# Local keys and values for 192 rows instead of 256, the nearer 64 in plain fp32

## The diff under test

The bkv block makes the upper token tile (128 rows) as before. The 64 nearer rows of the tile below it are made in plain fp32: x_near holds their x (acts_hi + acts_lo, added once by VectorE at step 24.5), and for each weight tile `near_keys` multiplies it by the raw weights, the value columns into partitions 0 to 63 of a bank and the key columns into 64 to 127, at four and a quarter tiles ahead of the tile's place. VectorE writes w_lo over the raw weights, so its split waits for this. The row scale of these 64 rows is applied by rstd1_low. Logits, softmax and bias tables of group B are 192 wide instead of 256.

```diff
-B_KEYS = 256
+B_KEYS = 3 * CHUNK
+B_TILES = ((2, CHUNK), (3, P))
+NEAR_BANK = 7
...
+    put(24.5, ("xnear",))
+    for j in range(PAIRS):
+        i = TILE_NO["bkv", j]
+        put(i - AHEAD - 0.25, ("near", i))
...
+                    if key_rows(b, t) < P:
+
+                        act.wait_ge(near_done, PAIRS)
+                        copy(nat[0:CHUNK, t, 0:256], bank[NEAR_BANK][CHUNK:, 0:256])
+                        copy(v_b[0:CHUNK, t - 2, :], bank[NEAR_BANK][0:CHUNK, 0:256], in_evac, rstd1_low[0:CHUNK])
+                        continue
...
             elif kind == "split":
                 i = step[1]
                 dve.wait_ge(hi_ready, i + 1)
+                if IN_ORDER[i][0] == BLOCK["bkv"]:
+
+                    dve.wait_ge(near_done, IN_ORDER[i][1] + 1)
...
+            elif kind == "xnear":
+                dve.wait_ge(x_ready, KT)
+                v.tensor_tensor(x_near[:].rearrange("p (h k) r -> p h k r", h=2), wide(acts_hi[:, :, TT - 2, :, CHUNK:]), wide(acts_lo[:, :, TT - 2, :, CHUNK:]),
+                                ALU.add).then_inc(x_rows_ready, 1)
...
+        def near_keys(i):
+
+            j, half = IN_ORDER[i][1], BLK // 2
+            loaded(i, 0)
+            if j == 0:
+                pe.wait_ge(x_rows_ready, 1)
+                fresh(NEAR_BANK)
+                acc_emptied[NEAR_BANK] = (in_evac, tiles_evacuated(BLOCK["bkv"], 0))
+            for k in range(2):
+                for n, cols in enumerate((slice(half, BLK), slice(0, half))):
+                    ins = nc.tensor.matmul(bank[NEAR_BANK][CHUNK * n:CHUNK * (n + 1), 0:half], x_near[:, 2 * j + k, :], w_raw[slot_of[i]][:, k, cols],
+                                           start=j == k == 0, stop=j == PAIRS - 1 and k == 1)
+            ins.then_inc(near_done, 1)
+
+        def own_keys(i, part, j):
+
+            if part % 2:
+                return
+            if part == 0:
+                pe.wait_ge(lo_ready, i + 1)
+            k, t, first, last = part // 2, TT - 1, j == 0, j == PAIRS - 1
+            if first and k == 0:
+                fresh(t)
+                acc_emptied[t] = (in_evac, tiles_evacuated(BLOCK["bkv"], 1))
+            ins = three(bank[t][:], quarter(acts_hi, t, 2 * j + k), quarter(acts_lo, t, 2 * j + k), w_hi[:, i % HI_RING, k, :],
+                        w_lo[slot_of[i]][:, k, :], first and k == 0, last and k == 1)
+            if k:
+                ins.then_inc(pair_done, 1)
```

More of the change, by code:

```diff
@@ L47 @@
 HEADS = D // HD
-COLUMNS = 229
+COLUMNS = 230
 SUPER = D_FF // BLK
@@ L384, in trunk_kernel @@
     ss_x, mean_sq, rstd1, rstd1q, iw = column(4), column(32), column(4), column(2), column(8)
+    rstd1_low = column(1)
     k_ss, k_rstd, q_ss, q_rstd = column(32), column(32), column(8), column(8)
@@ L463, in trunk_kernel @@
     kT_a = tensor("kT_a", [4, SEQ], F32, keys_at)
+    x_near = tensor("x_near", [KT, CHUNK], F32, keys_at + 8192)
     MIXED_X_AT = keys_at + 8192 + TT * 4 * ROWS * 4
@@ L582, in trunk_kernel @@
     par_loaded, lam_loaded, table_loaded = sem("par_loaded"), sem("lam_loaded"), sem("table_loaded")
-    masks_loaded, resid_loaded, halo_loaded = sem("masks_loaded"), sem("resid_loaded"), sem("halo_loaded")
+    masks_loaded, x_rows_loaded = sem("masks_loaded"), sem("x_rows_loaded")
     bias_stored, stored = sem("bias_stored"), sem("stored")
@@ L599, in trunk_kernel @@
     k_rstd_ready, k_normed, k_turned = sem("k_rstd_ready"), sem("k_normed"), sem("k_turned")
+    near_done = sem("near_done")
     q_rstd_ready, q_normed, q_turned = sem("q_rstd_ready"), sem("q_normed"), sem("q_turned")
@@ L610, in trunk_kernel @@
     oT_ready = sem("oT_ready")
-    xq_ready, pad_ready, q_squared, q_copied = sem("xq_ready"), sem("pad_ready"), sem("q_squared"), sem("q_copied")
+    x_rows_ready, pad_ready, q_squared, q_copied = sem("x_rows_ready"), sem("pad_ready"), sem("q_squared"), sem("q_copied")
     halo_copied, halo_ready, halo_squared, halo_x2_ready, halo_summed = (sem("halo_copied"), sem("halo_ready"), sem("halo_squared"),
@@ L658, in over, with key_rows @@
         return ap.rearrange("p (n a) -> p n a", a=1).to_broadcast([ap.shape[0], n, size])
+    def key_rows(b, t):
+        return dict(B_TILES)[t] if b == BLOCK["bkv"] else P
     def norm_source(step):
@@ L665, in norm_source @@
             return natq[0:ROWS, 0:g * w], (g, w), q_ss[0:ROWS, 0:g]
-        return nat[:, step[2], 0:g * w], (g, w), k_ss[:, step[2] * g:(step[2] + 1) * g]
+        rows = slice(0, key_rows(b, step[2]))
+        return nat[rows, step[2], 0:g * w], (g, w), k_ss[rows, step[2] * g:(step[2] + 1) * g]
     def every_head(rows, heads, size):
@@ L855, in _ @@
                                                    ALU.mult, ALU.subtract))
-                else:
-                    linked(nc.gpsimd.memset(dst[:, :, 0:near - s0], -HIDDEN))
                 pool.wait_ge(bias_loaded[table_no], 16)
@@ L867, in _ @@
                 pool.wait_ge(pair_done, MIX_END)
-                pool.dma_start(resid[0:OWN, :], xq[0:OWN, :]).then_inc(resid_loaded, 16)
+                pool.dma_start(resid[0:OWN, :], xq[0:OWN, :]).then_inc(x_rows_loaded, 16)
                 pool.wait_ge(q_turned, len(q_norms))
                 for c in range(COLS):
-                    pool.dma_start(x_halo[HALO * c:HALO * (c + 1), :], xq[OWN:, c * BLK:(c + 1) * BLK]).then_inc(halo_loaded, 16)
+                    pool.dma_start(x_halo[HALO * c:HALO * (c + 1), :], xq[OWN:, c * BLK:(c + 1) * BLK]).then_inc(x_rows_loaded, 16)
                 pool.dma_start(conv_par[:], conv_in).then_inc(conv_loaded, 16)
@@ L973, in _ @@
                     act.wait_ge(squares_used, norm_no[step])
-                nc.scalar.activation(squares[0:src.shape[0], 0:g * w], src, ACT.Square,
-                                     scale=rstd1q[0:ROWS, 0:1] if kind == "qnorm" else 1.0).then_inc(squares_ready, 1)
+                scale = rstd1q[0:ROWS, 0:1] if kind == "qnorm" else rstd1_low[0:CHUNK] if src.shape[0] < P else 1.0
+                nc.scalar.activation(squares[0:src.shape[0], 0:g * w], src, ACT.Square, scale=scale).then_inc(squares_ready, 1)
             elif kind == "kturn":
@@ L1026, in _ @@
                     act.wait_ge(shared_full, uses[("mix", 1)][0][2])
+                if group_of(HEAD_ORDER[m]) == "b":
+                    for k, (_, keys) in enumerate(B_TILES):
+                        copy(mixed[g - 2][0:keys, k, m % 4, :], heads4(shared)[0:keys, k, :], pT_ready if k else None)
+                    continue
                 for k in range(0, kts, 2):
-                    copy(mixed[k // 2 if g == 1 else g - 2][:, :, m % 4, :], heads4(shared)[:, k:k + 2, :], pT_ready if k == kts - 2 else None)
+                    copy(mixed[k // 2][:, :, m % 4, :], heads4(shared)[:, k:k + 2, :], pT_ready if k == kts - 2 else None)
             elif kind == "probs":
@@ L1147, in _ @@
                 own = slice(P - ROWS, P)
-                v.tensor_tensor(xq_own[:, :, ::-1].rearrange("p (h k) r -> p h k r", h=2), wide(acts_hi[:, :, TT - 1, :, own]), wide(acts_lo[:, :, TT - 1, :, own]), ALU.add).then_inc(xq_ready, 1)
+                v.tensor_tensor(xq_own[:, :, ::-1].rearrange("p (h k) r -> p h k r", h=2), wide(acts_hi[:, :, TT - 1, :, own]), wide(acts_lo[:, :, TT - 1, :, own]), ALU.add).then_inc(x_rows_ready, 1)
             elif kind == "bias_copy":
@@ L1172, in _ @@
                 dve.wait_ge(shared_full, shared_value)
+                v.tensor_copy(rstd1_low[0:CHUNK], rstd1[CHUNK:, TT - 2:TT - 1])
                 v.tensor_copy(rstd1q[0:ROWS, :], bank[shared][0:ROWS, 0:2]).then_inc(rstd1q_ready, 1)
@@ L1190, in _ @@
                 dve.wait_ge(k_rstd_ready, k_norms.index(b) + 1)
-                view = nat[:, t, 0:g * w].rearrange("p (g w) -> p g w", g=g)
-                v.tensor_tensor(view, view, over(k_rstd[:, t * g:(t + 1) * g], g, w), ALU.mult).then_inc(k_normed, 1)
+                rows = slice(0, key_rows(b, t))
+                view, rstd = nat[rows, t, 0:g * w].rearrange("p (g w) -> p g w", g=g), over(k_rstd[rows, t * g:(t + 1) * g], g, w)
+                if key_rows(b, t) < P:
+                    v.scalar_tensor_tensor(view, view, rstd1_low[0:CHUNK], rstd, ALU.mult, ALU.mult).then_inc(k_normed, 1)
+                else:
+                    v.tensor_tensor(view, view, rstd, ALU.mult).then_inc(k_normed, 1)
             elif kind == "qscale":
@@ L1324, in _ @@
                 if c == 0:
-                    dve.wait_ge(resid_loaded, 16)
+                    dve.wait_ge(x_rows_loaded, 16 * (COLS + 1))
                 cols, acc = resid[0:OWN, c * BLK:(c + 1) * BLK], bank[OUT_BANKS[c]]
@@ L1331, in _ @@
                 dve.wait_ge(pair_done, UP_AT)
-                dve.wait_ge(halo_loaded, 16 * COLS)
+                dve.wait_ge(x_rows_loaded, 16 * (COLS + 1))
                 edge = x_halo[0:COLS * HALO, :]
@@ L1493, in mm @@
                     if j == 0 and k == 0:
-                        pe.wait_ge(xq_ready, 1)
+                        pe.wait_ge(x_rows_ready, 2)
```

(27 more changed lines are left out.)

## What the kernel has to compute

```python
h = rms_norm(x, norm1_g)                                  # (512, 2048)
proj = h @ w_in                                           # split: aq ak av | bq bk bv | cq ck cv ciq cik ciw
bq = rms_norm(bq.reshape(B, L, 8, 128), b_q_norm)         # 8 query heads
bk = rms_norm(bk.reshape(B, L, 2, 128), b_k_norm)         # 2 key/value heads
ob = sliding_window_attention(bq, bk, bv, bias_b, sinks)  # a chunk of 64 queries sees its own chunk and the one before
x = x + concat(oa, ob, oc) @ w_out
x = x + (gelu(causal_dwconv(g)) * u) @ w_down             # g, u = split(rms_norm(x) @ w_up)
```

## Where the time went without the edit

| what | value |
|---|---|
| median of 3 timed runs | 671.45 us |
| span of the profiled execution, slowest core | 670.5 us |
| spans of the eight cores | 662.8 to 670.5 us |
| TensorE busy | 628.4 us, 94% |
| VectorE, ScalarE, GpSimd busy | 181.4, 163.2, 54.8 us |
| read from HBM | 201.65 MB |
| share of the chain that ended last | TensorE 80%, DMA 14% |
| DMA share 109 to 131, 131 to 150, 150 to 205, 205 to 250, 250 to 572 us | 0.54, 0.86, 0.99 to 1.00, 0.80, 0.99 to 1.00 |
| TensorE busy in 205 to 250 us | 43.51 of 45 us |

### Profiler output for the unedited kernel

The page is one execution under the profiler, slowest core; times in us unless marked ns, Lnnn a source line. Parts: engine busy times, 40 slices in busy tenths (PEclk is TensorE's granted clock), DMA queues, the critical chain, the costliest instruction groups (busy, mean ns, idle before and its releaser), DMA issues.

```text
span 670.5 us, 7573 instructions; the slowest of 8 cores (662.8 to 670.5 us)
## 1 busy us (share of the span) xinstructions
PE 628.4 (94%) x3020; PEld 324.2 (48%) x3020; DVE 181.4 (27%) x404; ACT 163.2 (24%) x334; POOL 54.8 (8%) x87
## 2 busy tenths in 40 slices
PE   4999999999999999999999999999999999866676
PEld 3877678787988993223333333333333333211111
DVE  2764879735336420022110110011011101000000
ACT  5866732522235440001210111011101110000000
POOL 2000000172613020000000000000000000000000
PEclk9999999999999999999999999999999999999899
DMA  7999945689999599999999999999999999999992
GB/s 206 295 300 333 325 168 190 209 264 303 317 322 317 181 275 322 339 332 332 313 343 324 340 331 335 336 338 328 335 333 333 337 341 328 331 339 335 340 321 101
DMA packets 40909, 202.72 MB, mean 302 GB/s; under 512 B 4848, under 2 KB 11776, under 8 KB 22122
## 3 DMA queue, kind: packets, MB, share of 16 engines
q1 hardware_dynamic: 40170, 200.66, 90.8%
q0 software_dynamic: 704, 1.58, 1.1%
HBM read 201.65 MB, written 0.57 MB: 302 GB/s over the span
## 4 chain that ended last, share of the span: by engine, by line
PE 80%; DMA 14%; DVE 3%; ACT 2%; issue 1%; SPq 0%; ACTq 0%
PE bank L1558 23%; PE bank L1424 15%; DMA w_two<-in_w_down 13%; PE bank L1409 7%; PE bank L1498 6%; PE bank L1410 6%; PE bank L1411 6%; PE bank L1431 5%; PE bank L1440 2%; PE bank L1465 2%; PE bank L1735 2%; PE bank L1687 2%; PE bank L1581 1%; DVE w_lo L1143 1%; DMA w_raw<-in_w_ckv 1%; ACT w_hi L892 1%
## 5 line engine op out<-in xcount | busy, mean ns | idle before, releaser
L1558 PE MATMUL bank<-w_two,x2T 128*66 128x512 f32 x320 | 140.0, 594 | 0.0
L1424 PE MATMUL bank<-w_two,gated 128*64 128x512 f32 x296 | 71.3, 611 | 25.5 <-DMA w_two<-in_w_down 25.4
L1558 PEld LDWEIGHTS bank<-w_two,x2T 128*66 128x66 f32 x320 | 43.4, 138 | 94.6 <-issue 94.6
L1380 DVE SCALAR_TENSOR_TENSOR conv<-bank,conv_par,conv 128x64 f32<-128x64 f32 x88 | 18.9, 277 | 217.2 <-ACT conv L1090 216.8
L1409 PE MATMUL bank<-w_hi,acts_hi 128*128 128x512 f32 (+2 forms) x192 | 73.1, 381 | 2.0 <-DVE w_lo L1143 1.9
L1410 PE MATMUL bank<-w_lo,acts_hi 128*128 128x512 f32 (+2 forms) x192 | 71.8, 374 | 0.0
L1411 PE MATMUL bank<-w_hi,acts_lo 128*128 128x512 f32 (+2 forms) x192 | 71.3, 371 | 0.0
L1424 PE MATMUL bank<-w_two,x2T 128*64 128x512 f32 x288 | 68.1, 602 | 0.0
L1424 PEld LDWEIGHTS bank<-w_two,gated 128*64 128x64 f32 x296 | 19.0, 137 | 74.8 <-DMA w_two<-in_w_down 42.4
L1143 DVE TENSOR_TENSOR w_lo<-w_raw,w_hi 128x1024 fp32r<-128x1024 f32 (+1 forms) x40 | 45.3, 1145 | 12.9 <-ACT w_hi L892 12.6
L892 ACT ACTIVATE w_hi<-w_raw 128x1024 fp32r<-128x1024 f32 (+1 forms) x40 | 38.7, 992 | 28.0 <-PE bank L1411 25.9
(11 more groups left out here) (228 smaller groups left out, 627.8 us busy)
## 6 DMA issues: line engine op xcount, KB each, us to landing
w_two<-in_w_up SPq DMA_DIRECT2D x76, 1024.0 KB, 27.0
w_two<-in_w_down SPq DMA_DIRECT2D x37, 1024.0 KB, 31.6
w_raw<-in_w_in SPq DMA_DIRECT2D x32, 512.0 KB, 17.7
w_two<-in_w_out SPq DMA_DIRECT2D x15, 1024.0 KB, 14.9
w_raw<-in_w_up SPq DMA_DIRECT2D x24, 512.0 KB, 26.3
w_two<-in_w_q SPq DMA_DIRECT2D x11, 1024.0 KB, 7.0
w_two<-in_x_and_v SPq DMA_DIRECT2D x7, 1024.0 KB, 13.0
w_raw<-in_w_down SPq DMA_DIRECT2D x13, 512.0 KB, 31.2
```

Of the source, the lines that this page charges most:

```text
L1380: ins = v.scalar_tensor_tensor(conv[:, j, :], window, cp[:, tap:tap + 1], conv[:, j, :], ALU.mult, ALU.add)
L1424: ins = nc.tensor.matmul(bank[b][OWN * k:OWN * (k + 1), :], lhs(k), tile_of(i)[:, k, :], start=first, stop=last)
L1558: ins = nc.tensor.matmul(bank[b][0:ROWS, :], x2T[:, 2 * j + part, :], tile_of(i)[:, part, :], start=j == 0 and part == 0, stop=j == PAIRS ...
```

## Expected

TensorE was taken to bound the kernel up to about 250 us, memory after that. Most of the gain was lost to waiting; 1 us of scores and 0.5 us of softmax waits stayed: 671.45 - 1.5 = 670.0 us, between 666.5 and 672.8.

## On the chip

About level: a run takes 0.38% more time than it did.

The changed kernel takes 673.82 us (median) beside 671.31 us for the kernel before, a ratio of 1.0038 with a 95% interval of 1.0028 to 1.0049: 2.5 us slower, where 1.5 us faster was forecast.

What follows compares the result with a forecast made beforehand.

Steps and rivals of the forecast that it cites:

- That the saving would be eaten by a wait: At the turn of the A keys: the chain doesn't shorten, TensorE gets there in 14.0 us and waits 3.8 us.
- The price of a group: Added plain fp32 products: about 0.12 us an instruction at half width, 0.95 us for each weight tile, 7.6 us in all.
- The cq block starts at 148 us, where it did before: Behind the A keys' turn near 146.6 us: less of the last tile left, xq_own ready 1.25 us later, start unchanged.
- What stays is 1 us of scores and 0.5 us of softmax waits: Group B: eight score products cut by a quarter save 1 us, softmax waits perhaps 0.5 us; this gain reaches the end.
- Memory: Bounds the kernel only after about 250 us, where its share of time is full; no term in the sum.
- The strongest way to slower: Added products of two column halves don't overlap, cost 1.9 us a tile, push A keys' end 9.5 us; kernel 674.8 us.

## Review

### Why the prediction was wrong

**The main cause.** The changed kernel is slower because TensorE stands idle for 2.5 us at the turn of the A keys, which the kernel before never does, and because on about half of the cores its clock is granted at half behind that wait. GpSimd's root of the A keys, which stands in the chain that TensorE waits for, was cut from 32 columns to 8, so that the whole wait went and nothing else changed in TensorE's work (three quarters of the A keys' rows were left without their norm). That kernel took 669.78 us beside 674.07 us for the changed one on the same chip: 4.3 us, where the whole slowdown is 2.5 us. Without the wait the change is 0.27% faster than the kernel before. In the kernel before, a shorter root (16 columns) gained nothing: ratio 1.0004 (0.9993 to 1.0015).

**That the saving would be eaten by a wait: right.** The prediction said that the groups of fp32 products ahead of the end of the A keys move it later, that the chain behind it (eviction, squares, GpSimd's root of 6.31 us, VectorE's scaling) doesn't shorten, and that TensorE would get there too early. The last eviction moved by 4.3 us on the same core, and the chain kept its length. The wait was 2.5 us, not 3.8, as TensorE's way there was longer: 15.4 us (128.14 to 143.56 on core 1), not 14.0, for four groups at 1.21 us stood on it, where the prediction counted three at 0.95. Only four groups stand ahead of the end of the A keys, not five, but each cost more, which hid the miscount: the turn came at 146.0 to 147.0 us, near the forecast 146.6, by luck in part.

**The price of a group: too low.** The prediction took half of the 0.24 us of a 512 column instruction, 0.95 us a tile. Measured: 1.21 us, 9.7 us in all, so TensorE's own work in the block fell by 1.4 us and not by 3.5. The eight instructions span 1.01 us; the rest lies at the borders, where the step from the last rounded product into the group is 0.33 us and that from the first one behind it 0.34 us, against 0.23 us between rounded products. The Trainium skill, TensorEngine Tiling (Array Packing), Key Properties, says that changing the tiling mode drains the engine; by that rule two borders a tile cost time here. The 0.1 us more at each border fits that rule, but doesn't show it: behind the turn's fp32 transposes, which use the whole array, the first rounded product has a step of 0.31 us as well, and rounded products 64 wide between 128 wide ones, in the version named below, kept 0.23 us. The passage between plain fp32 and rounded products is a rival that no run settles.

**"The cq block starts at 148 us, where it did before": the step that failed.** The prediction had the cq block 1.4 us behind the turn. On the three cores whose clock stayed up it was 2.04 us, and the cq block started 0.8 to 1.0 us later than before (core 0: 147.32 to 148.35). There the turn came 1.7 us later, and only 0.7 us of the last tile's work fell away behind it (2.71 to 2.04 us), half of what I had counted. On the others the clock was the rest: 0.50 in whole microseconds behind the wait, and 2.9 to 3.7 us from the turn to the cq block. The prediction counted the wait as idle time alone, with no price for what follows it. The Trainium skill, TensorE: Matmul & The Clock Gate, Part 1, gives the array two states, 1.2 GHz after idleness and 2.4 GHz when busy; the granted clock of 0.50 and 1.00 in these rows is just that. Here TensorE had been busy without a gap for tens of microseconds, and 2.5 us of idleness were followed by the low clock on five of eight cores (four of eight in a second profile), while 1.1 us were on none.

**"What stays is 1 us of scores and 0.5 us of softmax waits": the second step that failed.** From the start of the cq block to the output projection TensorE needs 0.5 us more than before (103.17 instead of 102.68 us), where the prediction had 1.5 us less. The eight score products gave 0.6 us and the products behind them 0.17, but transposes and products on 64 partitions took 0.9 us back (2 x 0.14 + 2 x 0.30), the products beside those transposes 0.19, and TensorE's waits here grew from 1.42 to 1.64 us instead of falling. With the nearer rows made by rounded products in their old place and all else of the change kept, the kernel was not faster than before: ratio 1.0005 (0.9994 to 1.0015).

**The sum, put right.** At the full clock the cq block starts 0.8 to 1.0 us later and the narrow group B costs 0.5 us: such cores come to the output projection 1.2 to 1.5 us later than before. The cores with the low clock come 2.4 to 4.1 us later. The kernel lost 2.5 us.

**Memory: right to leave out.** The later end of the A keys left the DMA engines idle more in 109 to 131 us (share 0.31 instead of 0.54). But with the turn of the A keys moved 1.5 tiles later that share stayed as low and the kernel was 0.16% faster than before; there the DMA engines had caught up by 250 us (38.1 MB between 109 and 250 us, median of the cores, beside 37.7 in the kernel before and 37.2 in the changed one). TensorE's place at 250 us is what reaches the end: 2.45 us there, 2.5 us at the end. Four kernels that ran on one chip bear it out: their output projections started at 248.45, 249.27, 249.70 and 249.86 us (medians of the cores), and they took 664.50, 665.54, 665.77 and 665.90 us.

**The strongest way to slower, as named, was another one.** It was that the column halves would not overlap, at 1.9 us a tile. They do: eight instructions take 1.01 us.

What stays open: why the clock falls on some cores and not on others with the same wait; and how much of the 4.3 us is the clock alone, as no run kept the wait of 2.5 us with the clock up on every core. The core that ended last had the low clock (673.5 us), but one whose clock stayed up took 671.8 us, and one with the low clock 665.2.

### What to carry to other kernels

When work is taken from an engine between two steps of a dependent chain, count the chain's end first: added work ahead of the chain's start moves it, removed work behind the start only turns into waiting. Price a wait of TensorE in a full pipeline not as its own length alone; here 2.5 us of waiting cost 4.3 us, and it was enough to move the waiting step behind work that was ready to get that back: the kernel was then 0.16% faster than before. Half the rows is not half the price: 64 partition pieces between 128 partition ones cost 0.14 to 0.30 us each, together more than the narrower products gave. And don't take the step of one instruction for all of its kind: one score product got 0.11 us shorter, the eight of them together 0.60 us and not 0.9.

### What the runs showed of the hardware

- TensorE's clock was granted at 0.50 behind 2.5 us of idleness on four or five of eight cores, at 1.00 on all behind 1.1 us, and below 1.00 on all (0.59 to 0.86 in 143 to 150 us) where 4.6 us of idleness came behind two shorter waits.
- GpSimd's power took 6.31 us on 128 x 32 elements, 3.76 us on 128 x 16 and 2.50 us on 128 x 8; a scalar operation ahead of it took 0.23 us on 128 x 32, but 1.24 us on 128 x 16 where it followed a memset.
- Plain fp32 products of 256 columns on two column halves took 1.01 us for 8 instructions, 0.13 us each; the two halves start 0.01 us apart and a pair follows the other every 0.21 to 0.26 us.
- Rounded products of 512 columns follow each other every 0.23 us whether their stationary side is 128 or 64 wide.
